# First layer: when attention's operands and the feed-forward shift's weights are asked for

### What is the reference?

```python
for l in range(DEPTH):
    # six modulation vectors: shift, scale, gate of the mixer; shift, scale, gate of the feed-forward
    sm, cm, gm, sf, cf, gf = split(silu(cond) @ mod_w[l] + mod_b[l], 6)   # mod_w: 2048 x 12288
    h = rms_norm(x, norm_mix_pre[l]) * (1 + cm) + sm
    q_a, k_a, v_a, q_b, k_b, v_b, u_c, v_c = split_projection(h, w_in[l])  # 2048 x 4608
    o_a = attention(q_a, k_a, v_a, cache_a_k, cache_a_v, rpb_a[l])
    o_b = window_attention(q_b, k_b, v_b, cache_b_k, cache_b_v, sink_b[l])
    o_c = chunk_gmlp(u_c, v_c, gmlp_w[l], gmlp_b[l], gmlp_ln_g[l], gmlp_ln_b[l])
    x = x + gm * rms_norm(concat(o_a, o_b, o_c) @ w_out[l], norm_mix_post[l])
    h = rms_norm(x, norm_ffn_pre[l]) * (1 + cf) + sf
    f = (silu(h @ w_gate[l]) * (h @ w_up[l])) @ w_down[l]
    x = x + gf * rms_norm(f, norm_ffn_post[l])
# outputs: both x, and the context keys and values of each layer
```

### Which lines change?

Three things change, all but the helper's shape in the first layer only.

- The transfers of attention's operands wait for 62 pieces of the input projection (`ATT_PIECE`), the piece that the gate vector's last burst follows, and not for 32 (beside the wait for the turned input, which stays).
- One burst of the feed-forward shift is taken after piece 67 of the input projection. Attention keeps seven bursts, each the next one of the vector; the last burst of the shift leaves the output projection. The bursts of the scale there stand behind pieces 3, 6, 9, 12, 16, 18, 21, 24, and not 5, 8, 11, 13, 16, 19, 21, 24; the shift's own had stood behind piece 2.
- The queue asks for the modulation rows of attention's first burst ahead of the first four pieces of the output projection, and no longer behind them.

```diff
-OUT_MODS = [{2: (-1, range(4, 8))}, {2: (-1, range(4, 8))}]
-OUT_MODS[0].update({q: (h // 2, range(4 * (h % 2), 4 * (h % 2) + 4)) for h, q in enumerate((5, 8, 11, 13, 16, 19, 21, 24))})
-OUT_FETCH = [{q + 3 + h: (mi, js[2 * h:2 * h + 2]) for q, (mi, js) in mods.items() if mi >= 0 for h in range(2)}
+OUT_MODS = [{q: (h // 2, range(4 * (h % 2), 4 * (h % 2) + 4)) for h, q in enumerate((3, 6, 9, 12, 16, 18, 21, 24))},
+            {2: (-1, range(4, 8))}]
+OUT_FETCH = [{q + 3 + h: (mi, js[2 * h:2 * h + 2]) for q, (mi, js) in mods.items() if q > 3 for h in range(2)}
              for mods in OUT_MODS]
-OUT_ENDS = [{2: -1, 24: ND - 1}, {2: -1}]
+OUT_ENDS = [{0: -1, 24: ND - 1}, {2: -1}]
...
+ATT_BURST = [1, 0]
+
+
+def att_burst(l, i):
+
+    m, h = divmod(ATT_BURST[l] + i, 2)
+    return m, range(4 * h, 4 * h + 4)
...
-START_BURSTS = [QUARTER * n + r for n, rs in enumerate(((1, 4, 7, 10, 14), (1, 4, 7, 10, 13, 16), (1, 4, 7, 10, 13, 16), (1, 4, 7)))
+START_BURSTS = [QUARTER * n + r for n, rs in enumerate(((1, 4, 7, 10, 14), (1, 4, 7, 10, 13, 16), (1, 4, 7, 10, 13, 16), (1, 4, 7, 13)))
                 for r in rs]
...
+ATT_PIECE = QUARTER * 3 + 8
...
@@ the queue of SyncE @@
-                first_unit(u, w, 0)
-                for step, _, m_att in plan.at[(l, "attention")]:
-                    if step[0] == "mod_first":
-                        mod_chunk(m_att, l)
+                for i in range(7):
+                    if i == 1 - l:
+                        first_unit(u, w, 0)
+                    mi, js = att_burst(l, i)
+                    mod_chunk(m - ND + mi, l, js)
+                mi, js = OUT_MODS[l][min(OUT_MODS[l])]
+                mod_chunk(m + mi, l, js)
...
@@ GpSimd @@
-                pool.wait_ge(w_used, (plan.at[(l, "win")][0] + 4) * UNIT)
+                pool.wait_ge(w_used, (plan.at[(l, "win")][0] + 4) * UNIT if l else ATT_PIECE)
...
@@ TensorE, attention @@
-                    if kind in ("mod_first", "mod_second"):
-                        mod(m, range(UNIT // 2) if kind == "mod_first" else range(UNIT // 2, UNIT))
+                    if kind == "burst":
+                        mi, js = att_burst(l, step[1])
+                        mod(plan.at[(l, "att")][1] + mi, js)
```

### What did one profiled run look like?

The page is one execution under the profiler, slowest core; times in us unless marked ns, Lnnn a source line. Parts: engine busy times, 40 slices in busy tenths (PEclk is TensorE's granted clock), DMA queues, the critical chain, the costliest instruction groups (busy, mean ns, idle before and its releaser), DMA issues.

```text
span 2386.5 us, 27970 instructions
## 1 busy us (share of the span) xinstructions
PE 2284.0 (96%) x10686; PEld 1801.0 (75%) x10686; DVE 1624.8 (68%) x1739; ACT 985.6 (41%) x1277; POOL 69.2 (3%) x97
## 2 busy tenths in 40 slices
PE   5999889899999999999999999899999999999998
PEld 1776666578878888788876887687888888878886
DVE  2555464369888889889887997647888545454455
ACT  2332342264444444334436334347444444434443
POOL 1000110000000000000000001000000000000000
PEclk7999999999999999999999999999999999999999
DMA  8799879958878878778875896865877666656664
GB/s 309 277 354 330 305 239 331 324 168 307 280 259 292 290 259 296 248 273 290 286 259 179 306 331 236 305 198 177 282 267 253 204 193 190 189 183 194 188 220 149
DMA packets 269317, 609.91 MB, mean 256 GB/s; under 512 B 19116, under 2 KB 19296, under 8 KB 267840
## 3 DMA queue, kind: packets, MB, share of 16 engines
q1 hardware_dynamic: 264832, 589.37, 72.6%
q0 software_dynamic: 4352, 18.76, 2.1%
HBM read 603.79 MB, written 5.45 MB: 255 GB/s over the span
## 4 chain that ended last, share of the span: by engine, by line
PE 86%; DMA 6%; DVE 3%; issue 2%; ACT 2%; POOL 1%; SPq 1%; POOLq 0%; DVEq 0%; ACTq 0%
PE bank_A L845 40%; PE bank_B L845 39%; DMA mraw<-in_mod_w 5%; PE bank_X L931 2%; PE bank_M L903 2%; PE bank_M L892 1%; DVE wlo L1440 1%; DMA raw<-in_w_out 1%; PE bank_T L923 1%; ACT whi L1152 1%; ACT junk L1166 0%; DMA raw<-in_w_gate 0%; SPq L553 0%; PE bank_M L834 0%; POOL rstd L703 0%
## 5 line engine op out<-in xcount | busy, mean ns | idle before, releaser
L1440 DVE TENSOR_TENSOR wlo<-raw,whi 128x1024 fp32r<-128x1024 f32 x724 | 880.8, 1222 | 623.3 <-ACT whi L1152 622.6
L1152 ACT CAST whi<-raw 128x1024 fp32r<-128x1024 f32 x724 | 759.4, 1050 | 1190.4 <-PE bank_A L845 571.7
L845 PE MATMUL bank_A<-whi,xt_lo 128*128 128x512 f32 x1088 | 431.2, 396 | 3.7 <-DVE xt_lo L1489 3.7
L845 PE MATMUL bank_B<-whi,xt_lo 128*128 128x512 f32 x1104 | 433.9, 393 | 0.0
L845 PE MATMUL bank_B<-wlo,xt_hi 128*128 128x512 f32 x1104 | 430.3, 390 | 0.0
L845 PE MATMUL bank_B<-whi,xt_hi 128*128 128x512 f32 x1104 | 430.2, 390 | 0.0
L845 PE MATMUL bank_A<-wlo,xt_hi 128*128 128x512 f32 x1088 | 427.2, 393 | 0.0
L845 PE MATMUL bank_A<-whi,xt_hi 128*128 128x512 f32 x1088 | 426.5, 392 | 0.0
L1461 DVE SCALAR_TENSOR_TENSOR acc<-mraw,cond,acc 128x1024 f32<-128x1024 f32 x300 | 371.1, 1278 | 0.0
L845 PEld LDWEIGHTS bank_A<-whi,xt_lo 128*128 128x128 f32 x1088 | 206.3, 190 | 64.0 <-issue 21.7
L845 PEld LDWEIGHTS bank_B<-whi,xt_lo 128*128 128x128 f32 x1104 | 207.6, 188 | 54.9 <-issue 12.8
(11 more groups left out here) (227 smaller groups left out, 1606.5 us busy)
## 6 DMA issues: line engine op xcount, KB each, us to landing
mraw<-in_mod_w SPq DMA_DIRECT2D x384, 512.0 KB, 5.8
raw<-in_w_gate SPq DMA_DIRECT2D x176, 512.0 KB, 4.4
raw<-in_w_up SPq DMA_DIRECT2D x176, 512.0 KB, 4.5
raw<-in_w_down SPq DMA_DIRECT2D x176, 512.0 KB, 5.0
raw<-in_w_in SPq DMA_DIRECT2D x144, 512.0 KB, 5.3
raw<-in_w_out SPq DMA_DIRECT2D x64, 512.0 KB, 5.0
gate_mix<-gate_rows POOLq DMA_DIRECT2D x4, 1024.0 KB, 8.3
gate_ffn<-gate_rows POOLq DMA_DIRECT2D x4, 1024.0 KB, 9.0
```

The costliest lines, as they stand in the source:

```text
L845: mm = pe.matmul(bank[f"{pair}{s}"][:], xs[:, k, t], w[:, kb, :], start=(k == first and n == 0), stop=(k == (nk - 1 if last is None else l ...
L1152: act.copy(weights(u * UNIT + ph)[0], raw[:, ph % RING]).then_inc(hi_ready, 1)
L1440: dve.tensor_tensor(lo, raw[:, ph % RING], hi.bitcast(F32), ALU.subtract).then_inc(lo_ready, 1)
```

### What were the times without the change?

| | |
|---|---|
| median of 3 runs | 2382.43 us (2381.47 to 2394.24) |
| profiled execution, its own time | 2388.32 us |
| span of its profile | 2386.5 us |
| TensorE busy | 2284.0 us, 96% |
| VectorE busy | 1624.8 us, 68% |
| ScalarE busy | 985.6 us, 41% |
| modulation weights' issues | 384 of 512 KB, 5.8 us to landing |
| chain that ended last | 86% TensorE, 6% DMA (5% modulation weights) |

### What was predicted before the run?

The matrix engine was taken to bound the kernel, with only first-layer stops for late modulation weights and the clock lost beside them winnable. 9 + 1 + 6 = 16 us, less 1 for new alignments, gave 2367 us, range 2357 to 2378.

### Faster or slower?

Run time stayed within half a per cent, down by 0.21%.

The changed kernel takes 2383.66 us (median of 20 runs, 2375.39 to 2391.84) against 2385.06 us before (20 runs, 2381.47 to 2397.34). The ratio is 0.9979, with a 95% interval of 0.9969 to 0.9988: about 5 us faster, where 15 were forecast. The interval spans about 3 to 7 us; the two medians alone are 1.4 us apart, and the means of all runs 4.1 us.

The account below looks back on a forecast made before the run.

Parts of the forecast that it names:

- 1 us given back: Whole kernel: 1 us taken off the 16 us sum for new alignments.
- the first term: First layer's input projection: 9 us won by starting attention's loads after a later burst, with 2 us of stop left.
- the other two: First layer: 1 us won in attention by the early request, 6 us in the output projection from stops and clock.
- Input projection: First layer: loads meeting a burst three pieces away cost 7.6 + 2.0 + 1.2 = 11 us; 9 us won.
- Attention: First layer: early request removes the first burst's 1.1 us wait; 3.86 and 1.77 us waits stay; 1 us won.
- Output projection: First layer: nine bursts become eight, gaps widen; 6 us of stops and clock won; ACT's 12.57 us wait stays.
- The clock: First layer's input and output projections: clock lost beside stops, 0.91 in places, counted as won with them.
- The feared other side: Start of attention: late loads make the matrix engine wait some 15 us for cached keys, about 2388 us; slower 0.04.

### Why the forecast missed

The forecast was 2367 us, from 9 us won in the input projection, 1 us in attention, 6 us in the output projection and 1 us given back. The kernel gained 5 us: the first term nearly held, the other two failed. With the moved burst's 1.9 us taken out, the stages brought 7.8 us, -4.0 us and 1.2 us. The main cause is that TensorE now asks for the finished shift row earlier, while ScalarE's copy of that row from the accumulator to memory (TensorE needs it there to turn the row into columns) stands behind a cast that waits for late weight rows. This stops TensorE for 7.2 us in the output projection; with the copy alone put first, the kernel took 2377.24 us, 0.9948 of the kernel before (0.9932 to 0.9964), where the changed kernel has 0.9979 (0.9969 to 0.9988). The second cause is in attention, where the sooner request held back the last read-out, on which the next step waits; the forecast missed by 5.0 us there and by 4.8 us in the output projection, and undoing the one or the other makes the stage 3.6 or 6.6 us shorter.

- **Input projection: the mechanism right, the size 1 us too high.** The step was that attention's operand loads, asked for just ahead of a burst three pieces away, cost 7.6 us of stops and 3 us of half-speed clock, and that 2 us of stops would stay. Both parts are in the traces: from the burst ahead of the stops to the one behind them TensorE took 31.3 us before (244.67 to 275.95 us) and 21.6 us in the changed kernel (241.88 to 263.46 us). Delaying the loads alone in the kernel before shortens the stage by 10.1 us, and gives 2380.85 us (ratio 0.9966). In the changed kernel the stage is 5.9 us shorter with 1.9 us of burst added to it, so 7.8 us were won, with 2.8 us of stops left. From 240 to 262 us SyncE's queue moved 5.1 MB before, beside 2.2 MB on GpSimd's, and the modulation rows took 11.6 us (median) to land; in the changed kernel SyncE's moved 7.5 MB in the same time, and they took 7.1 us. The Trainium skill's "DMA: Bandwidth & Descriptors", section "Queues, rings and completion order", says that each DMA engine alternates between the queues it has work for, packet by packet. By that rule loads on GpSimd's queue slow the modulation rows on SyncE's although those are in another queue; the runs agree so far as the stops shrank from 7.6 to 1.0 us when only the loads were moved; that the queues alternate by packets, none of them shows.

- **Attention: the sign was wrong.** The forecast took the 1.1 us wait of the first burst as removable by asking for its rows sooner. The wait did go, but it had stood in front of another. The transposes need the last column's read-out, and they start 3.92 us after the last input piece in the kernel before (316.45 to 320.37 us) and 3.91 us after it (308.25 to 312.16) in the changed kernel with the old order of requests, where the burst did not wait at all. (The read-out is VectorE's copy of the finished column out of the accumulator.) Worse, the sooner rows made the output projection's first rows later: VectorE computes their low halves ahead of that read-out in program order, and the read-out came 1.45 us later. The stop became 3.47 us, the clock was 0.52 in the 5 us behind it, and attention got 4.0 us longer, not 1 us shorter. By its second burst 2.75 us of that are there; the rest comes behind the stop for modulation weights in the middle of attention, of 3.86 us before and 3.37 us after, where the clock of the next full 5 us window was 0.66 before and 0.50 after. With the old order of requests back, attention is 3.6 us shorter than in the changed kernel; the kernel's 0.9960 (0.9945 to 0.9975) overlaps the changed kernel's interval.

- **Output projection: the main miss.** The step was that one burst less and wider gaps would win 6 us, with ScalarE's wait of 12.57 us for the late output rows left as it was. Both parts of it are in the trace: the stops for modulation weights fell from 9.1 to 3.2 us, and ScalarE's wait is 12.53 us. The step that failed is the one that let ScalarE's wait stay at no new cost: what stands behind that wait on ScalarE was left out of the sum, and it cost 7.2 us. ScalarE's order now is: cast piece 4, then copy the finished row from `bank_M`. Before, the copy stood behind the cast of piece 6 and TensorE asked for it at piece 4, with a stop of 1.35 us; moving the vector's end from piece 2 to piece 0 made TensorE ask at piece 2, 5.8 us after the stage began, while the cast of piece 4 could only start 11.4 us after it. The stage got 3.1 us shorter, 1.9 us of that being the burst that had left it. With the copy ahead of the cast it is 110.6 us against 120.3 before: 7.8 us beside the burst's 1.9, in one execution of each. Up to 1.35 us of that is the stop for the copy that the kernel before had. So the 6 us had been there to win.

- **The clock.** The forecast counted the clock as won with the stops. Where new stops came, so did the lower clock: 0.50 and 0.69 behind the 7.2 us stop, 1.00 at the same place without it. The Trainium skill's "TensorE: Matmul & The Clock Gate", section "HAM oscillation — how this bites in real kernels", describes this pattern, in which waits for DMA bring the clock down and the work behind them pays. The runs here agree in that the 7.2 us stop was followed by 0.50 and the same place without it by 1.00. Not every stop does this: one of 1.99 us left the clock at 1.00 in one kernel and was followed by 0.50 in another.

- **The feared other side did not come.** It was that the late loads share the queues with weights and land too late, with a wait of 15 us for cached keys at the start of attention. The loads are on a queue of their own, GpSimd's, and no stop for the cached keys appears in any trace: loads that start at 274 us are there for the transposes from about 318 us on.

With both edits, the row copied first and the old order of requests, the kernel takes 2374.33 us, 0.9939 of before (0.9922 to 0.9956), some 14.6 us less: nearly the gain that was forecast for the change as it stood. The input projection of single executions differs by up to 3 us between kernels that have the same order there (255.8 and 259.0 us). The traces show this as stops for modulation weights and the clock behind them; why these differ stays open.

### What carries over to other kernels?

A change that moves a step earlier on the engine that consumes must be followed on the engine that produces: read what stands ahead of that producer's instruction in its own program order, and how long that waits. Here one line of a schedule put a 0.58 us copy behind a 12.5 us wait and took back 6.6 of the 7.8 us that the stage could win. A wait may be counted as won only if the next instruction's own operands are ready earlier too, and a request that is moved forward in an in-order queue has to be paid for by the one that it passes.

### What did the runs show of the hardware that was not expected?

- Twelve transfers on GpSimd's queue (2.2 MB), started within 8 us, came with 7.6 us of stops for 2 MB on SyncE's queue when they met a burst three pieces away, and with 1.0 us at that burst when they alone were moved. Where the next burst was six pieces away, in the changed kernel and those made from it, it stopped for 1.9 to 2.6 us; how much of this is owed to the loads no run shows. The same bytes cost less when they start at a better time.
- Stops were often paid twice, by the clock behind them, but their length alone does not tell. The stop of 7.22 us was followed by 0.50 and then 0.69, that of 3.47 us by 0.52. The stop of 1.99 us before attention's transposes left the clock at 1.00 with the old order of requests, and the same stop of 1.99 us was followed by 0.50 in the kernel with both edits:

```profile
312.16 1.06 PE L941 MATMUL bank_X<-ident,z 128*128 128x128 f32 x8 [1.99 <-DVE z L1639]
314.00:316.00 2.00, 1.32 (x11) 0.85 (x8) 0.69 (x1) 1.25 (x3) 2.00 (x4) 1.00 1.00 410
...
317.39 2.58 PE L941 MATMUL bank_X<-ident,z 128*128 128x128 f32 x12 [1.99 <-DVE z L1641]
318.00:320.00 2.00, 1.96 (x9) 1.23 (x7) 0.69 (x1) 1.99 (x3) 2.00 (x2) 0.50 1.03 416
```

- What the profile names as the end of a stop can be another engine's work. TensorE's 7.22 us were put down to "issue", but the copy on ScalarE ended at 382.99 us and TensorE's turn began at 383.09 us. The copy's own row named no wait, because the wait stood on the cast ahead of it. In the kernel before, a stop put down to VectorE's low half ended 0.10 us behind the same copy.
